# The decode tile's stages, placed in passes 1 and 2 instead of pass 0

### Which function is being tuned?

```python
proj = einsum('btd,de->bte', rmsnorm(x, norm_g), w_in)   # 1024 -> 7696
gm_uv, gm_gate, ssm_z, ssm_xbc, ssm_dt, mem_q, mem_gate = split(proj)
a_out = gmlp_branch(gm_uv) * silu(gm_gate)               # A: also returns v rows
b_out = mamba2_branch(ssm_z, ssm_xbc, ssm_dt, conv_state, ssm_state)  # B: also new states
c_out = memory_branch(mem_q, mem_gate, mem_k, mem_v)     # C: softmax over 256 memory tokens
y = rmsnorm(x + einsum('bte,ed->btd', concat([a_out, b_out, c_out]), w_out))  # D: 3072 -> 1024
```

### Which lines change?

The decode tile's stages P0, A and C run in pass 1, its stages B (with the conv) and D in pass 2. Its columns of `hnT` and `mixT` are kept from one pass to the next; nothing else is written to them. Every prompt instruction, every transfer and every buffer is the same in kind and number.

```diff
+    PS_A = 1
+    PS_C = 1
+    PS_B = 2
+    PS_D = 2
     for p in range(NPASS):
-        tiles = [(t * 128, 128, False) for t in range(4)]
-        if p == 0:
-            tiles.append((512, 64, True))
-        NT = 576 if p == 0 else 512
+        tiles_pr = [(t * 128, 128, False) for t in range(4)]
+        tiles = tiles_pr + ([(512, 64, True)] if p == PS_A else [])
+        tilesB = tiles_pr + ([(512, 64, True)] if p == PS_B else [])
+        tilesD = tiles_pr + ([(512, 64, True)] if p == PS_D else [])
+        NT = 576 if p == PS_A else 512
...
-            if p == 0:
+            if p == PS_A:
                 pv, pB = bank()
...
-                if p == 0:
+                if p == PS_B:
                     pv, pB = bank()
...
-        gens = [ssd_tile(i_, *t_) for i_, t_ in enumerate(tiles)]
+        gens = [ssd_tile(i_, *t_) for i_, t_ in enumerate(tilesB)]
...
-        if p == 0:
+        if p == PS_C:
             for sq in range(16):
...
-        for i, (c0, L, smp) in enumerate(tiles):
+        for i, (c0, L, smp) in enumerate(tilesD):
```

### What does the profiler show before the change?

The page is one execution under the profiler, slowest core; times in us unless marked ns, Lnnn a source line. Parts: engine busy times, 40 slices in busy tenths (PEclk is TensorE's granted clock), DMA queues, the critical chain, the costliest instruction groups (busy, mean ns, idle before and its releaser), DMA issues.

```text
span 1831.3 us, 21180 instructions; the slowest of 8 cores (1789.0 to 1831.3 us)
## 1 busy us (share of the span) xinstructions
PE 1275.1 (70%) x6772; PEld 610.5 (33%) x6772; DVE 912.1 (50%) x1651; ACT 557.1 (30%) x1015; POOL 140.7 (8%) x138
## 2 busy tenths in 40 slices
PE   2577975755577413969857878794778859766867
PEld 1323433322333313424423323342333324333323
DVE  3233285762342412255667544638673463767353
ACT  0233145342114000005244430424544023443420
POOL 2000002110000111100021000000120000022000
PEclk9977586665558555889866889887768988866879
DMA  9799350007641699674200134521013263200231
GB/s 182 140 222 186 70 133 1 1 23 164 178 130 37 122 196 188 109 239 147 103 1 1 59 125 152 196 88 59 1 47 115 81 208 137 93 1 1 81 115 69
DMA packets 96752, 192.25 MB, mean 105 GB/s; under 512 B 6254, under 2 KB 67510, under 8 KB 85892
## 3 DMA queue, kind: packets, MB, share of 16 engines
q1 hardware_dynamic: 59940, 147.13, 23.8%
q0 software_dynamic: 36704, 43.78, 17.3%
HBM read 192.41 MB, written 42.26 MB: 128 GB/s over the span
## 4 chain that ended last, share of the span: by engine, by line
PE 51%; DMA 16%; DVE 13%; issue 11%; ACT 6%; SPq 1%; POOL 1%; DVEq 0%; ACTq 0%; POOLq 0%
PE pp L415 47%; DMA wk<-ck 4%; PE pp L418 4%; DVE wk L1105 3%; DVE wk L433 3%; DVE wk L442 3%; DMA wk<-st_ssm 2%; ACT wk L426 2%; DMA wk<-x_p 2%; DMA ring<-w_mk 2%; ACT L426 2%; SPq L126 1%; DVE wk L448 1%; DMA wk<-cv 1%; DMA ring<-w_in 1%
## 5 line engine op out<-in xcount | busy, mean ns | idle before, releaser
L415 PE MATMUL pp<-hnT,ring 128*128 128x512 bf16 (+1 forms) x1760 | 400.7, 369 | 8.1 <-ACT wk L446 3.4
L418 PE MATMUL pp<-ident_b,wk 128*128 128x128 bf16 (+2 forms) x714 | 116.3, 271 | 187.6 <-DVE wk L442 76.4
L426 ACT ACTIVATE wk<-pp 128x512 bf16<-128x512 f32 (+3 forms) x281 | 154.9, 573 | 258.2 <-PE pp L415 253.6
L415 PEld LDWEIGHTS pp<-hnT,ring 128*128 128x128 bf16 x1760 | 152.5, 103 | 188.8 <-issue 60.0
L415 PE MATMUL pp<-ring,mixT 128*128 128x512 bf16 (+1 forms) x816 | 204.1, 394 | 8.4 <-DVE wk L1105 8.2
L426 ACT ACT_TABLE_LOAD x117 | 150.1, 1283 | 151.1 <-PE pp L415 84.7
L415 PE MATMUL pp<-ring,hnT 128*128 128x512 bf16 (+1 forms) x592 | 185.4, 437 | 11.4 <-ACT hnT L446 9.2
L433 POOL TENSOR_TENSOR wk<-d,wk 96x512 bf16<-96x512 bf16 x64 | 87.2, 1386 | 959.1 <-DVE wk L448 955.7
L433 DVE TENSOR_TENSOR wk<-wk 32x512 f32<-32x512 f32 (+6 forms) x134 | 99.6, 746 | 95.3 <-ACT wk L426 70.6
L418 PEld LDWEIGHTS pp<-ident_b,wk 128*128 128x128 bf16 (+2 forms) x714 | 68.0, 120 | 229.5 <-issue 226.3
L415 PE MATMUL pp<-wk 128*128 128x64 bf16 (+5 forms) x530 | 86.0, 283 | 63.3 <-ACT wk L426 28.4
(11 more groups left out here) (134 smaller groups left out, 1434.8 us busy)
## 6 DMA issues: line engine op xcount, KB each, us to landing
ring<-wc_in SPq DMA_DIRECT2D x45, 1024.0 KB, 6.5
ring<-wc_out SPq DMA_DIRECT2D x18, 1024.0 KB, 4.8
wk<-x_p SPq DMA_DIRECT2D x32, 512.0 KB, 6.3
ring<-w_in POOLq DMA_DIRECT2D x15, 1024.0 KB, 17.0
wc_in<-ring SPq DMA_DIRECT2D x15, 1024.0 KB, 10.9
wk<-st_ssm SPq DMA_DIRECT2D x16, 512.0 KB, 5.2
wk<-ck POOLq DMA_DIRECT2D x16, 512.0 KB, 12.7
wk<-cv POOLq DMA_DIRECT2D x16, 512.0 KB, 8.3
```

What stands on the lines that cost most here:

```text
L415: S.add("pe", lambda e: e.matmul(out, lhsT, rhs, start=start, stop=stop, skip_group_check=skip), r, w, cost=c)
L418: S.add("pe", lambda e: e.transpose(out, in_, ident), r, w, cost=0.11)
L426: o_ = S.add("act", lambda e: e.activation(out, in_, func, **kw), r, w, cost=0.25 + fsz(out) / 1200.0)
```

### How long did it take before?

| | before |
|---|---|
| median of 2 runs | 1847.88 us (1829.34 to 1866.43) |
| profiled execution, its time | 1832.82 us |
| its span on the slowest core | 1831.3 us |
| spans of the 8 cores | 1789.0 to 1831.3 us |
| PE busy | 1275.1 us (70%) |
| DVE busy | 912.1 us (50%) |
| ACT busy | 557.1 us (30%) |
| bytes moved by DMA | 192.25 MB, mean 105 GB/s |
| chain that ended last | PE 51%, DMA 16%, DVE 13%, issue 11% |

### What was predicted before the run?

Pass 0's decode attention loop was taken as bound by DMA transfers, not an engine. 33 us from the loop plus 8 us from the o_gv wait, less 6 us for projections, took 1832.8 to 1798 us (1765 to 1832, 8 of 10 cases).

### Faster or slower?

The edit saved 2.7% of the run time.

The changed kernel takes 1787.56 us (median of 11 runs, 1776.38 to 1821.57) against 1835.87 us for the kernel before in the same comparison (10 runs, 1825.01 to 1912.6). The ratio is 0.9728, with a 95% interval of 0.9696 to 0.9759: about 50 us (0.0272 x 1835.87), faster by more than 2%. The ratio leaves out executions in which the cores of a die ran some per cent longer at a lower granted clock; the medians and ranges have them in. The profiled execution took 1784.16 us, its cores 1760.6 to 1782.6 us.

The account below looks back on a forecast made before the run.

Parts of the forecast that it names:

- a store that pass 0 no longer waits for: Pass 0's 16 us wait behind the o_gv store should shrink in pass 1; counted as 8 us won.
- decode projections: Moved decode projections no longer hide under pass 0's weight loads; an estimated 6 us lost.
- the first term: Decode attention loop: moving it from pass 0 to pass 1 takes net 33 us off a saturated stretch.
- The main cause: Pass 0's decode attention loop is bound by DMA transfers, carrying K and V caches plus w_out's f32 loads and bf16 copies.
- 50 us of w_out traffic: DMA time leaving the loop: 36 us for five f32 w_out blocks, another 14 us for their five copies.
- 17 us of bf16 blocks: In pass 1 the loop meets six bf16 weight blocks (6.3 MB) instead, about 17 us.
- The end of pass 0 had room: The 50 us of w_out loads and copies leave the loop for pass 0's end, which can take them.
- The small terms: 8 us won on the o_gv store wait in pass 0, against 6 us lost on decode projections.
- The SSM state loop cost about the same: The SSM state loop, moved to pass 2, should cost the same there.
- The slower outcome: Pass 0 returns nothing, two buffers pace the loop, decode projections are paid in full: about 1870 us; chance of slower 0.07.

### Why was the prediction right, and which terms of it were off?

The prediction was 1798 us, 35 us off the profiled 1832.8 us, with a range of 1765 to 1832 us and the better chance, narrowly, on faster by over 2%. The kernel takes 1787.56 us, a ratio of 0.9728 (0.9696 to 0.9759), about 50 us off. Its sum was 33 us from the decode attention loop, 8 us from a store that pass 0 no longer waits for, and 6 us lost on decode projections. The mechanism of the first term was right and its size too low; the other two came out right in their sum only.

**The main cause was named rightly, and is shown.** The decode attention loop of pass 0 ran on saturated DMA engines (94% busy), because it read the K and V caches at the same time as pass 0's f32 loads of w_out and the stores of their bf16 copies. In a later pass w_out comes as bf16, and five of its six blocks are on chip before the loop begins. The loop went from 149.7 to 105.6 us, the median load of K from issue to landing from 12.7 to 6.6 us on the slowest core, and TensorE's waits for cache loads there from 80.4 to 35.8 us. Two runs show that the neighbours and not the place are the cause: with all decode work left in pass 0 and only the f32 loads of w_out taken to pass 1 (pass 0 projects with other weights in their place), the kernel took 0.9774 of the time before and the loop 108.8 us; with the change in full but the f32 loads and copies done again beside the loop, the loop was back at 146.1 us and the kernel at 0.9931.

**Traffic of another queue is enough to slow the loop; order in the gpsimd queue is not needed for it.** With 16 plain copies of 1 MB by the sync queue beside the loop of the changed kernel, and nothing added to the gpsimd queue, the loop grew from 105.6 to 173.7 us. The Trainium skill, in "Trainium Kernel Development and Optimization", Key Constraints, has transfers issued by the sync, scalar and gpsimd queues run on the same 16 DMA engines and interleave. This case's traces agree: the loads of V in that loop took 18.8 us from issue to landing (median) against 8.7 us. What order in the gpsimd queue added before the change was not tried by itself. In the trace of the kernel before (slowest core) that queue stood for 35.5 us ahead of w_out loads until cache loads had landed, but of the four loads of K issued next behind a w_out load three then still waited 0.4 to 3.7 us for TensorE to free their buffer, so the order of issue seems to have cost little; the order in which one queue's transfers are carried out stays open. So does whether the DMA engines themselves are the limit or the DRAM behind them, which all these transfers share too. The Trainium skill, in "DMA: Bandwidth & Descriptors", section "SWDGE vs HWDGE vs iDMA", has loads that convert f32 to bf16 go by gpsimd only; no run here shows that.

**The loop's term was undersized: 33 us predicted, 44 us measured.** The prediction took 50 us of w_out traffic out of the loop and put 17 us of bf16 blocks back in. The first part came out at 40 us: so much longer the loop became when the loads and copies were put back beside it (105.6 to 146.1 us). The second came out at nothing: in the loop after, the sync queue used 0.7% of the DMA time (0.25 MB), because on the slowest core five of the six blocks were issued between 581 and 749 us, before the first score matmul at 785.5 us, and the sixth at 895.6 us, after the last one at 890.0 us. A whole-pass byte count was charged to a stretch that those bytes do not fall into. The two errors go opposite ways, and the error left over was the smaller for it.

**The end of pass 0 had room, as predicted.** With the w_out loads beside the prompt's own heads and projection, that stretch of pass 0 took 70.3 us, against 72 to 73 us in the later passes of the kernel before.

**The small terms had the right sum by luck.** The prediction won 8 us on a wait of 16 us in pass 0 behind the store of o_gv, an output of the decode tile, and lost 6 us on decode projections: 2 us net. The two stretches that hold them, from the start of a pass to the first softmax reciprocal, gave 1 us net over all passes, but out of much larger parts. Up to the first dt projection pass 0 gave 46 us (268.6 to 222.2 us), pass 1 took 26 us and pass 2 took 12 us. From there on pass 0 gave 144 us, pass 1 took 14 us and pass 2, with the SSM state loop, 143 us; with 5 us won in pass 3 this part lost 8 us, which the prediction did not have. The o_gv wait is gone (3.0 us to landing, and nobody waits), and so is one of 15.1 us for x_s on the slowest core; in their place that core waits 47.9 and 18.6 us for pass 0's own weight blocks, where it had one such wait of 16.8 us before.

**Some 6 us of the profiled difference lie between the cores.** In the two profiled executions the median core gained 42 us and the slowest, which sets the time, 49 us. The prediction had no such term, and no run shows its cause.

**The SSM state loop cost about the same in its new place, as said.** From the first to the last load of a state it took 137.5 us in pass 0 and 136.3 us in pass 2, between the median first and last starts; the median of the cores' own lengths is 137.8 and 131.6 us.

**The slower outcome did not come about.** The prediction's strongest way to be slower, about 1870 us, had three conditions. Pass 0 would return nothing; it returned 46 us up to its first dt projection. The loop would be paced by its two buffers and not by the DMA engines; it fell by 44 us when traffic left the engines. At 80% DMA share after the change 63% of the chain within the loop is still cache loads, and what more buffers would bring was not tried. The decode projections would be paid in full in a busy pass; pass 1 did grow by 26 and 14 us in the two stretches that have them.

**Spreading the decode work as such brought little that could be measured.** With the conv, the SSM part and the output projection moved and the attention loop left in pass 0, the ratio was 0.9959 (0.9913 to 1.0005), and the loop still 151.6 us. With the loop, its projections and the output projection moved alone, to pass 1, it was 0.9806 (0.9741 to 0.9872). The rest up to 0.9728 may belong to moving the other stages as well; the intervals overlap, so how much that is worth stays open, and so does its mechanism.

### What carries over to other kernels?

When a stage is bound by transfers, list what else moves in that stretch of the trace, and price it by its share of DMA time there: the 50 us of w_out traffic counted that way came out as 40 us of loop when put back. The price is rough: 47 us of copies beside the same loop came out as 68 us. Either of the two can move: taking the one-time weight conversion away (0.9774) was worth nearly as much as rearranging the whole decode tile (0.9728), though that run's pass 0 projects with other weights, and a kernel that keeps its result would need w_out before pass 0's projection. And place bytes by the windows in which they really run before charging them to a stage: those that are prefetched ahead of it cost it nothing.

### What did the runs show of the hardware?

Transfers that share the DMA engines cost each other more than their own time here; why is not shown. The cache loads took 6.0 us of all 16 engines per MB nearly alone (79.0% of 107 us for 14.05 MB) and 7.5 us per MB beside DRAM to DRAM copies (58.5% of 176 us for 13.65 MB). The copies themselves took 3.4 us per MB (26.5% of 176 us for 13.66 MB), where the kernel before had 2.7 us per MB (10.8% of 192 us for 7.62 MB) for its mix of stores and loads on that queue. So an estimate from bytes alone was too low here: 37 us of copies in the loop, by the price of before (13.66 MB at 2.7 us), took 46.6 us of DMA time and lengthened the loop by 68 us.
